# A hybrid flow-matching backbone on eight cores: set-up batches, stores and query evacuations in another order, and attention planned with late conditioning tiles

## The chip, the cores and the metric

One program runs on the 8 cores of one Trainium2 chip, each core on its own share of the batch; no core waits for another. The metric is the device time of the slowest core in microseconds (us), as the median of several executions. PE is the matmul engine (TensorE), DVE VectorE, ACT ScalarE, POOL GpSimd, SP the engine that here only issues DMAs.

## What is computed

Two layers, shared by a context pass over prompts and a denoising step over samples. Each layer, with `h` a norm of `x` that is scaled and shifted by the conditioning:

```
h = rmsnorm(x, norm1_g) * (1.0 + sc1) + sh1
mixed = concat([diff_attention, gqa_attention, ssm_mixer, mla_attention])   # of h @ w_in
x = x + g1 * (mixed @ w_out)
h = rmsnorm(x, norm2_g) * (1.0 + sc2) + sh2
x = x + g2 * (relu(h @ w1) ** 2 @ w2)
```

The six modulations (sh1, sc1, g1, sh2, sc2, g2) are `silu(cond) @ w_ada + b_ada`: 6 x 1024 columns in each layer. Besides the two `y`, the new keys, values and latent vectors of the context and the final SSM states are outputs. Query and key heads are rotated (two products with cosine and sine tables), some are normalised per head. The SSM is a complex diagonal recurrence in two directions, followed by a gated unit.

## The kernel before

**Tiling.** Everything is kept transposed: features on 128 partitions, tokens in three groups g = 0, 1, 2 of 512 columns. Each engine has its own program, written out by hand in order; semaphores join them. What is issued first on an engine runs first, and a wait holds up all that is behind it. SP and POOL issue the DMAs, each in its own order (`sync_program`, `gpsimd_program`).

**Set-up of layer 0.** Four batches j of SSM parameters are built (`BUILD`): DVE makes products in 12 operations (`("prod", j)`, L817 and, as the last, L963); PE transposes and multiplies them (`("tr", j, .)` L998, `("mm", j, .)` L1008 and L1009); ACT copies the transposes (L803); DVE folds the results (`("mm", j, .)`, L817 and L982); POOL makes its own products (L1040 to L1049); SP stores the batch in DRAM with three DMAs (`("out", j)`, L777 to L779). The staging buffers exist once, so DVE's fold, ACT's copy and POOL's products of batch j wait until the store of batch j-1 has landed. Between the batches lie the norms of the three token groups (`dve_h` L672, `act_h` L712) and `early` work of each group: matmuls for the SSM input and the values, ACT's copies (L1188, L1196 to L1198), and SP's stores of values (`sp_early`, L1205, four a group). The copies of group g reuse the staging that the stores of group g-1 read. Rotation tables (`rope`, 2 MB) are loaded by SP at L2331, once `h` of group 2 is done.

**In-projection.** Ten weight tiles (`TILES`: dk0, dk1, gk, ckv, cq6, cq7, gq0, gq1, dq0, dq1) by three groups. `inproj_order` fixes one order of stages for all engines: M the eight matmuls (L1235), RAW a copy of raw keys for a store, T, T0 and UT the rotation products on DVE (L1339, L1340), N the normalised product, COMB the matmuls that join the products, EV the evacuation of the joined result into the query or key buffer. A query evacuation of dq0 or dq1 is four copies of 32 partitions, on ACT (L1321) or on DVE (L1401), as `ev_on_dve` says. Weight tiles pass through a ring of four, filled by POOL (L1427). After tile 5, POOL clears the query buffer (`"zero"`, a memset, L1055) once batch 3's store has landed, since that buffer also holds the batches' staging. Behind this in POOL's order come 16 small DMAs (L1058), a memset of the value buffer (L1441), the past keys and values, masks, and ring tiles 6 to 9. SP stores the raw keys (L1411: RAW number n; n = 5 is dk1 of group 2) and the normalised ones (L1416).

**Attention.** 24 head units in 208 steps: a score step (PE L1488), its exponential (ACT L1522), a PV step (PE L1509). Between them run the SSM (L1575 to L1588 on PE, much of DVE and POOL), the gated unit (L1597), the heads' normalisation, and the conditioning of what comes next: `ada` tile n is 256 KB, loaded by POOL (`adai`, L1736) into one of two buffers, used by PE in eight matmuls of two columns (L730), and its result is copied by DVE (`adac`, L1729). Tile n+2 is loaded when tile n has been used. Layer 0 has 48 such tiles, layer 1 has 32. All these small products of PE share bank 7.

`attention_orders` writes each engine's order ahead of time. It simulates the engines with a fixed cost for each operation (`ada` 0.4, `adac` 0.25, `adai` 0.6, a tile's arrival 6.0 after its issue, 0.2 between dependent operations) and picks by rank whatever can start; `ada` has the lowest rank on PE. The table `ended` gives the times at which what was issued before attention is there: SSM parameters and the first two conditioning tiles. The order that comes out binds the engines; the costs do not. Tiles 0 and 1 are issued at the end of `pool_inproj`.

After attention PE runs the output projection (L1892) of groups 0, 1 and 2, and DVE adds it to x (L1901). For that SP loads x again, 2 MB a group (L1867): group 0 when the SSM is done, group 1 when the gated unit is done, group 2 when attention is done. The MLP follows (L1914, L1924, L1930, L1938, L1947).

Of the kernel before, what the change touches and what calls it, by code (L numbers as in the profile page):

```python
# [276 lines left out]
def attention_orders(ada):  # L277

    work = attention_work(ada)
    ended = {("prm", 0): 14.0, ("prm", 1): 16.0, ("tile", 0): 2.0, ("tile", 1): 3.0}  # L280
    left = {e: [x for x in work if work[x][0] == e] for e in ("pe", "act", "dve", "pool")}
# [89 lines left out]
def _emit(book):  # L371
# [134 lines left out]
    prm = [bfx(i * 7168, 2048) for i in range(2)]  # L506
# [559 lines left out]

    def ev_on_dve(stage, t):
        return stage in ON_DVE or (stage == "EV" and t == "dq1")

# [25 lines left out]
    LASTM = [s for s in ORDER if s[0] == "M"][-1]  # L1095
    LASTV = [s for s in ORDER if s[0] in ("N", "CAST", "T", "T0", "UT") or ev_on_dve(s[0], s[1])][-1]
    LASTA = [s for s in ORDER if s[0] in ("SQ", "RAW", "R") or (s[0] in EVS and not ev_on_dve(s[0], s[1]) and not (s[1] == "gk" and s[2] == 2))][-1]

    def VOUT(l):
# [60 lines left out]
    def ev_key(l, stage, t, g):  # L1160
        return (v_in if ev_on_dve(stage, t) else a_in, (l, stage, t, g))

# [124 lines left out]
    def act_inproj(l):  # L1287
# [3 lines left out]
        for st, t, g in ORDER:  # L1291
# [14 lines left out]
            elif st == "R":  # L1306
# [8 lines left out]
                act.activation(out=ri[n % 2], in_=ri[n % 2], func=AF.Exp, scale=-0.5).then_inc(*a_in.mark((l, "R", t, g)))  # L1315
            elif st in EVS and not ev_on_dve(st, t):
                for w in sACT.new(ev_from(l, st, t, g), *(VOUT(l) if st in ("EVK20", "EVK31") else []),
                                  *([(g_sb, (l, "zero"))] if t in QUERIES else [])):
                    act.wait_ge(*w)
                for dst, src in ev_parts(st, t, g):  # L1320
                    ins = act.copy(dst, src)  # L1321
                ins.then_inc(*a_in.mark((l, st, t, g)))

    def dve_inproj(l):
# [17 lines left out]
        for st, t, g in ORDER:  # L1342
# [49 lines left out]
            elif st == "T":  # L1392
                for w in sDVE.new((v_in, (l, "N", t, g))):
                    dve.wait_ge(*w)
                products(st, t, g, zi[ZNO[t, g] % 2], 2, 3)
            elif st in EVS and ev_on_dve(st, t):
                for w in sDVE.new(ev_from(l, st, t, g), *(VOUT(l) if st == "EVKR" else []),
                                  *([(g_sb, (l, "zero"))] if t in QUERIES else [])):
                    dve.wait_ge(*w)
                for dst, src in ev_parts(st, t, g):  # L1400
                    ins = dve.tensor_copy(dst, src)  # L1401
                ins.then_inc(*v_in.mark((l, st, t, g)))

    def sp_inproj(l):
        for st, t, g in ORDER:
            if st == "RAW":
# [3 lines left out]
                dst, src = (nkr_d[l, :, g, :], raw[n % 2][64:96, :]) if t == "kr" else (ndk_d[l, int(t[2]), :, g, :], raw[n % 2])  # L1410
                sp.dma_start(out=dst, in_=src).then_inc(*d_raw[n % 2].mark((l, n)))  # L1411
            elif st == "N" and t in ("ckv", "gk"):
                n = ZNO[t, g]
# [741 lines left out]
    def vector_program():  # L2155
# [59 lines left out]
        for l in range(2):  # L2215
            if l == 0:
                dve_h("n1", 0, 0)
                built(0, "mm")
                built(1, "prod")
                dve_h("n1", 0, 1)  # L2220
            dve_h("n1", l, 2)
            if l == 0:
                built(1, "mm")
                for j in (2, 3):
                    built(j, "prod")
                    built(j, "mm")
            dve_inproj(l)
# [81 lines left out]
    def sync_program():  # L2309
# [14 lines left out]
        for l in range(2):  # L2324
            sp_early(l, 0)
            if l == 0:
                sp_build(0, ("out", 1))

            for w in sSP.new(h_done("n1", l, 2), *([(d_park, 2)] if l else [])):
                sp.wait_ge(*w)  # L2330
            sp.dma_start(out=rope, in_=rope_d).then_inc(*d_rope.mark(l))  # L2331
            sp_early(l, 1)
            if l == 0:
                sp_build(0, ("out", 2))
            sp_early(l, 2)
            if l == 0:
                sp_build(0, ("out", 3))
            sp_attention(l)
# [220 lines left out]
```

## Time and profile before

| | us |
|---|---|
| median of 3 runs | 1937.8 |
| the three runs | 1926.63, 1937.8, 1987.33 |
| the profiled execution | 1913.55 |
| its span, slowest core | 1912.5 |
| spans of its eight cores | 1895.1 to 1912.5 |
| PE, DVE, ACT, POOL busy | 1588.8, 1069.2, 880.4, 510.9 |

The profile is of one execution, of which the slowest core is shown. Its page gives busy time by engine, the span in slices, the chain of work that ended last, and the costliest groups of instructions. Other views list the instructions in order of time (a row has start, duration, engine, line, operation, tiles, number merged, and in brackets the idle time of that engine before it and what released it), the busy time of each engine in chosen stretches, and the DMA issues with their time to landing. Times are counted from the span's start. Neighbouring rows of one kind are merged.

### The profile page before, as it was taken

Reading aid. Unit: us, or ns where it says so; the run is one execution under the profiler, and the core shown is the slowest. Engines: PE = TensorE matmul, PEld = TensorE weight load, DVE = VectorE, ACT = ScalarE, POOL = GpSimd, SP = SyncE. Lnnn points to the kernel's source line nnn. Section 1 sums busy time; section 2 is a strip of 40 time slices with the busy share of each in tenths; the row PEclk is TensorE's granted clock in tenths of the full one; section 3 lists DMA queues with packets and bytes.
Section 4 is the critical chain, followed back from the end, with each engine's and each line's share of the span. In section 5 each row is a group of like instructions: output and inputs, shape, how many; then the busy total and the mean of one; then the engine's idle time right before and its main releaser. Section 6 shows DMA issues by size and latency. Waiting matters only on the chain.

```text
span 1912.5 us, 25490 instructions; the slowest of 8 cores (1895.1 to 1912.5 us)
## 1 busy us (share of the span) xinstructions
PE 1588.8 (83%) x7766; PEld 714.5 (37%) x7766; DVE 1069.2 (56%) x1965; ACT 880.4 (46%) x1263; POOL 510.9 (27%) x658
## 2 busy tenths in 40 slices
PE   1668668776887999999998777887788999999995
PEld 0343224333233344444443322334332444444442
DVE  6663658994453666565335257699734473242334
ACT  3635468776682432111124466787777431202123
POOL 4255505775111002232310310377710100000000
PEclk9878789998998999999999888899999999999997
DMA  9854614445427152323232840534531502223203
GB/s 172 224 143 115 81 37 85 106 88 84 102 66 147 36 111 45 67 48 86 67 87 105 178 92 0 113 82 91 86 90 45 118 15 45 55 45 78 45 1 132
DMA packets 91108, 163.14 MB, mean 85 GB/s; under 512 B 36336, under 2 KB 55408, under 8 KB 84704
## 3 DMA queue, kind: packets, MB, share of 16 engines
q0 software_dynamic: 37616, 76.11, 25.0%
q1 hardware_dynamic: 53360, 85.40, 13.8%
q8 instruction: 67, 1.10, 0.2%
q14 instruction: 65, 0.53, 0.1%
HBM read 195.55 MB, written 42.01 MB: 124 GB/s over the span
## 4 chain that ended last, share of the span: by engine, by line
PE 55%; DVE 17%; issue 9%; DMA 7%; POOL 5%; ACT 5%; SPq 0%; DVEq 0%; ACTq 0%; POOLq 0%
PE pp L1938 17%; PE pp L1914 16%; PE pp L1488 5%; PE pp L1509 4%; DMA Ur<-wada 4%; PE pp L1892 3%; DVE Qr L817 2%; PE pp L1597 2%; PE pp L1235 2%; DVE Xr L1698 2%; DVE Xr L1635 1%; DVE Xr L1619 1%; PE pp L633 1%; ACT Nr L627 1%; DVE Qr L1401 1%
## 5 line engine op out<-in xcount | busy, mean ns | idle before, releaser
L1522 ACT ACTIVATE Xr<-pp 128x1024 bf16<-128x1024 f32 x416 | 411.2, 1023 | 144.4 <-PE pp L1488 137.8
L1914 PE MATMUL pp<-Hr,Vr 128*128 128x512 bf16 x1536 | 341.5, 383 | 0.0
L1938 PE MATMUL pp<-Kr,Vr 128*128 128x512 bf16 x1536 | 338.0, 382 | 0.0
L1924 ACT ACTIVATE Vr<-pp 128x512 bf16<-128x512 f32 x192 | 114.3, 597 | 442.2 <-PE pp L1914 429.9
L1509 PE MATMUL pp<-Xr,Vr 128*128 128x512 bf16 (+1 forms) x896 | 262.2, 374 | 47.1 <-DVE Xr L1635 47.1
L1488 PE MATMUL pp<-Qr,Kr 128*128 128x512 bf16 (+1 forms) x896 | 258.2, 377 | 31.0 <-DVE Qr L1401 15.8
L1947 DVE SCALAR_TENSOR_TENSOR Xr<-pp,mod_sb,Xr 128x512 f32<-128x512 f32 x192 | 143.1, 750 | 161.7 <-PE pp L1938 160.8
L1914 PEld LDWEIGHTS pp<-Hr,Vr 128*128 128x128 bf16 x1536 | 151.1, 99 | 182.7 <-issue 6.0
L1938 PEld LDWEIGHTS pp<-Kr,Vr 128*128 128x128 bf16 x1536 | 150.8, 98 | 182.4 <-issue 4.7
L1930 DVE TENSOR_TENSOR Kr<-Vr 128x512 bf16<-128x512 bf16 x192 | 90.1, 477 | 192.9 <-ACT Vr L1924 192.8
L1235 PE MATMUL pp<-Hr,Xr 128*128 128x512 bf16 x480 | 130.7, 425 | 21.2 <-DVE Xr L1361 10.7
L1509 PEld LDWEIGHTS pp<-Xr,Vr 128*128 128x128 bf16 x896 | 88.1, 99 | 157.1 <-issue 77.2
L1488 PEld LDWEIGHTS pp<-Qr,Kr 128*128 128x128 bf16 x896 | 74.4, 99 | 150.0 <-issue 130.0
L627 ACT ACTIVATE Nr<-Xr 128x512 bf16<-128x512 f32 x96 | 56.3, 621 | 160.3 <-PE pp L633 141.0
L817 DVE TENSOR_TENSOR Qr<-Qr 128x512 f32<-128x512 f32 (+4 forms) x155 | 98.7, 661 | 10.8 <-ACT Qr L785 6.3
L672 DVE SCALAR_TENSOR_TENSOR Nr<-Xr,mod_sb,Nr 128x512 f32<-128x512 f32 x96 | 71.8, 766 | 58.0 <-ACT Nr L652 48.3
L1736 POOL DMA_DIRECT2D Ur<-wada x80 | 46.0, 575 | 207.3 <-PE pp L730 203.1
L1966 POOL DMA_DIRECT2D Vr<-w x16 | 8.7, 546 | 302.6 <-PE pp L1914 302.0
L1892 PE MATMUL pp<-Hr,Kr 128*128 128x512 bf16 x384 | 86.8, 388 | 1.0 <-DVE Xr L1901 0.6
L1235 PEld LDWEIGHTS pp<-Hr,Xr 128*128 128x128 bf16 x480 | 50.4, 107 | 90.7 <-issue 47.6
L1635 DVE COPY Xr<-pp 64x512 f32<-64x512 f32 x96 | 66.1, 688 | 1.3
L1968 POOL DMA_DIRECT2D Vr<-w x16 | 8.6, 541 | 207.2 <-PE pp L1938 206.0
(215 smaller groups left out, 2036.8 us busy)
## 6 DMA issues: line engine op xcount, KB each, us to landing
Vr<-w POOLq DMA_DIRECT2D x32, 1024.0 KB, 10.4
Ur<-wada POOLq DMA_DIRECT2D x80, 256.0 KB, 4.2
Xr<-xT SPq DMA_DIRECT2D x6, 2048.0 KB, 13.7
Xr<-prm_dr SPq DMA_DIRECT2D x16, 512.0 KB, 4.3
Xr<-tab_dr SPq DMA_DIRECT2D x16, 384.0 KB, 5.0
xpark<-Xr SPq DMA_DIRECT2D x3, 2048.0 KB, 6.5
Xr<-xpark SPq DMA_DIRECT2D x3, 2048.0 KB, 10.3
yT<-Xr SPq DMA_DIRECT2D x3, 2048.0 KB, 6.3
```

The source lines that it names most:

```text
L817: return chain(dve.tensor_tensor(out=out, in0=a, in1=b, op=op), key)
L1235: ins = pe.matmul(bank(b), lhsT=ring[n % RING][:, c, :], rhs=Ht[:, c, g * 512:(g + 1) * 512], start=(c == 0), stop=(c == 7))
L1488: ins = pe.matmul(PP[i % 2][:, at:at + n], lhsT=Kt[:, kt, kc], rhs=Qt[:, g, hs, qc], start=(at % 512 == 0), stop=True, skip_group_check=True)
L1509: ins = pe.matmul(bank(obank(u, e))[:, qc], lhsT=V4[:, vt, h["v"], 64 * e:64 * e + 128], rhs=pT[i % 3][:, at:at + n], start=(k == 0 and j ...
L1522: act.activation(out=pT[i % 3], in_=PP[i % 2][:, :], func=AF.Exp, scale=UNITS[u][1]["sc"]).then_inc(*a_ex.mark((l, i)))
L1635: dve.tensor_copy(Ob[u % 2][here, :], b[here, :]).then_inc(*v_un.mark((l, u, i)))
L1892: ins = pe.matmul(bank(b), lhsT=wo[f][:, c, :], rhs=Ht[:, c, g * 512:(g + 1) * 512], start=(c == 0), stop=(c == 7))
L1914: ins = pe.matmul(bank(b), lhsT=W1V[n % 4][:, c, m0:m0 + 128], rhs=Ht[:, c, g * 512:(g + 1) * 512], start=(c == 0), stop=(c == 7))
L1924: act.activation(out=rl[n % 4], in_=bank(PBANK["w1", l, q, g, j]), func=AF.Relu).then_inc(*a_rl.mark((l, q, g, j)))
L1930: dve.tensor_tensor(out=aT[:, j, g * 512:(g + 1) * 512], in0=rl[n % 4], in1=rl[n % 4], op=MUL).then_inc(*v_w1.mark((l, q, g, j)))
L1938: ins = pe.matmul(bank(b), lhsT=W2V[2 + j // 4][:, j % 4, f * 128:(f + 1) * 128], rhs=aT[:, j, g * 512:(g + 1) * 512], start=(j == 0), sto ...
L1947: dve.scalar_tensor_tensor(out=Xt[:, g, f, :], in0=bank(PBANK["w2", l, q, g, f]), scalar=mod[:, l, 40 + f, cd:cd + 1], in1=Xt[:, g, f, :], ...
```

## The change

Four things change, none of them in what is computed.

1. DVE makes the products of batch 2 before it scales group 2, and those of batch 3 before it folds batch 2.
2. SP loads `rope` before it stores batch 1, stores the values of group 2 before batch 2, and stores batch 3 only after the raw key store n = 5, inside `sp_inproj`.
3. Of the six query evacuations of dq0 and dq1, DVE makes dq0 of group 1 and dq1 of groups 0 and 2, where it made the three of dq1; ACT makes the other three. This holds in both layers.
4. The planner of attention is told that conditioning tiles 0 and 1 arrive at 26 and 27 us of attention, where it was told 2 and 3. They are loaded where they were. All engines' orders in both layers' attention come from this plan.

```diff
@@ def attention_orders(ada):
-    ended = {("prm", 0): 14.0, ("prm", 1): 16.0, ("tile", 0): 2.0, ("tile", 1): 3.0}
+    ended = {("prm", 0): 14.0, ("prm", 1): 16.0, ("tile", 0): 26.0, ("tile", 1): 27.0}
...
-    def ev_on_dve(stage, t):
-        return stage in ON_DVE or (stage == "EV" and t == "dq1")
+    def ev_on_dve(stage, t, g):
+        return stage in ON_DVE or (stage == "EV" and (t, g) in (("dq0", 1), ("dq1", 0), ("dq1", 2)))
...
@@ def sp_inproj(l):
                 sp.dma_start(out=dst, in_=src).then_inc(*d_raw[n % 2].mark((l, n)))
+                if l == 0 and n == 5:
+                    sp_build(0, ("out", 3))
...
@@ def vector_program():
                 built(1, "prod")
                 dve_h("n1", 0, 1)
+                built(2, "prod")
             dve_h("n1", l, 2)
             if l == 0:
                 built(1, "mm")
-                for j in (2, 3):
-                    built(j, "prod")
-                    built(j, "mm")
+                built(3, "prod")
+                built(2, "mm")
+                built(3, "mm")
             dve_inproj(l)
...
@@ def sync_program():
             sp_early(l, 0)
-            if l == 0:
-                sp_build(0, ("out", 1))
 
             for w in sSP.new(h_done("n1", l, 2), *([(d_park, 2)] if l else [])):
                 sp.wait_ge(*w)
             sp.dma_start(out=rope, in_=rope_d).then_inc(*d_rope.mark(l))
+            if l == 0:
+                sp_build(0, ("out", 1))
             sp_early(l, 1)
+            sp_early(l, 2)
             if l == 0:
                 sp_build(0, ("out", 2))
-            sp_early(l, 2)
-            if l == 0:
-                sp_build(0, ("out", 3))
             sp_attention(l)
```

## Rows read from the trace of the kernel before

**Rows 1.** Timelines of three engines, set-up and in-projection: start us, us, engine

```profile
91.60 2.21 DVE L672 SCALAR_TENSOR_TENSOR Nr<-Xr,mod_sb,Nr 128x512 f32<-128x512 f32 x2 [11.08 <-ACT Nr L652]
...
106.92 7.89 DVE L817 TENSOR_TENSOR Qr<-Qr 128x512 f32<-128x512 f32 x11
...
127.52 0.48 ACT L1196 COPY Kr<-pp 128x384 f32<-128x384 f32 x1 [18.87 <-DMA ndgv<-Kr]
...
139.29 1.94 PE L998 MATMUL pp<-Qr 128*128 128x128 f32 x8 [14.07 <-DVE Qr L963]
...
148.57 5.70 PE L1235 MATMUL pp<-Hr,Xr 128*128 128x512 bf16 x16
...
162.93 0.59 ACT L1305 COPY Xr<-pp 128x512 f32<-128x512 f32 x1 [6.69 <-DMA ndk<-Xr]
...
170.76 0.59 ACT L1305 COPY Xr<-pp 128x512 f32<-128x512 f32 x1 [1.69 <-PE pp L1235]
```

**Rows 2.** Timeline of SP's queue: rope load and group 1's value stores

```profile
110.06 0.56 SPq L2331 DMA_DIRECT2D Xr<-rope  x1
110.71 2.08 SPq L1205 DMA_DIRECT2D ndgv<-Kr  x4
```

**Rows 3.** Line L1205, layer 0's twelve value stores

```profile
DMA to landing us min/median/max: 3.0/4.0/16.7
```

**Rows 4.** One stretch: busy us by engine, clock, DMA share, GB/s

```profile
101.00:104.00 3.00, 2.70 (x25) 2.38 (x25) 1.18 (x3) 2.85 (x9) 3.00 (x1) 1.00 0.00 0
```

**Rows 5.** Timeline of POOL: start of batches 2, 3; query memset

```profile
120.98 1.06 POOL L1040 TENSOR_TENSOR Qr<-Qr 128x512 f32<-128x512 f32 x1 [12.98 <-DMA prm_dr<-Qr]
...
138.81 1.14 POOL L1040 TENSOR_TENSOR Qr<-Qr 128x512 f32<-128x512 f32 x1 [4.64 <-DMA prm_dr<-Qr]
...
171.72 10.35 POOL L1055 MEMSET Qr<- 128x12288 f32 x1
```

**Rows 6.** The chain of work: start us, us, what

```profile
215.43 6.68 DMA Xr<-win
...
478.90 13.05 DMA Ur<-wada
```

**Rows 7.** Timelines at the end of layer 0's in-projection

```profile
265.56 0.69 DVE L1339 TENSOR_TENSOR Xr<-pp,Xr 128x512 bf16<-128x512 f32 x1 [2.14 <-PE pp L1235]
...
268.56 8.42 DVE L1401 CAST Qr<-pp 32x512 bf16<-32x512 f32 x12
...
277.66 1.86 PE L1488 MATMUL pp<-Qr,Kr 128*128 128x512 bf16 x4 [7.89 <-DVE Qr L1401]
...
278.76 1.94 ACT L1522 ACTIVATE Xr<-pp 128x1024 bf16<-128x1024 f32 x2 [10.23 <-PE pp L1488]
```

**Rows 8.** Timeline of PE, layer 0's tiles 0, 3 and 8

```profile
281.59 0.40 PE L730 MATMUL pp<-csT_sb,Ur 128*128 128x2 bf16 x8
...
291.78 0.34 PE L730 MATMUL pp<-csT_sb,Ur 128*128 128x2 bf16 x8 [1.52 <-DMA Ur<-wada]
...
323.24 0.34 PE L730 MATMUL pp<-csT_sb,Ur 128*128 128x2 bf16 x8
```

**Rows 9.** Timeline of PE, end of layer 0's attention; layer 1's last tile

```profile
492.10 0.35 PE L730 MATMUL pp<-csT_sb,Ur 128*128 128x2 bf16 x8 [6.18 <-DMA Ur<-wada]
...
583.72 0.92 PE L1509 MATMUL pp<-Xr,Vr 128*128 128x256 bf16 x7 [1.40 <-DVE Xr L1635]
...
586.92 0.35 PE L730 MATMUL pp<-csT_sb,Ur 128*128 128x2 bf16 x8 [2.10 <-DVE mod_sb L1729]
...
593.28 0.35 PE L730 MATMUL pp<-csT_sb,Ur 128*128 128x2 bf16 x8 [3.19 <-DMA Ur<-wada]
593.97 6.33 PE L1892 MATMUL pp<-Hr,Kr 128*128 128x512 bf16 x15 [0.34 <-issue]
...
1398.75 0.34 PE L730 MATMUL pp<-csT_sb,Ur 128*128 128x2 bf16 x8
```

**Rows 10.** Line L1736, all loads of conditioning tiles

```profile
DMA to landing us min/median/max: 3.4/4.2/13.4
```

More of the change, by code:

```diff
@@ L1095, in _emit @@
     LASTM = [s for s in ORDER if s[0] == "M"][-1]
-    LASTV = [s for s in ORDER if s[0] in ("N", "CAST", "T", "T0", "UT") or ev_on_dve(s[0], s[1])][-1]
-    LASTA = [s for s in ORDER if s[0] in ("SQ", "RAW", "R") or (s[0] in EVS and not ev_on_dve(s[0], s[1]) and not (s[1] == "gk" and s[2] == 2))][-1]
+    LASTV = [s for s in ORDER if s[0] in ("N", "CAST", "T", "T0", "UT") or ev_on_dve(*s)][-1]
+    LASTA = [s for s in ORDER if s[0] in ("SQ", "RAW", "R") or (s[0] in EVS and not ev_on_dve(*s) and not (s[1] == "gk" and s[2] == 2))][-1]
     def VOUT(l):
@@ L1160, in ev_key @@
     def ev_key(l, stage, t, g):
-        return (v_in if ev_on_dve(stage, t) else a_in, (l, stage, t, g))
+        return (v_in if ev_on_dve(stage, t, g) else a_in, (l, stage, t, g))
     def pe_early(l, g, parts="uv"):
@@ L1315, in act_inproj @@
                 act.activation(out=ri[n % 2], in_=ri[n % 2], func=AF.Exp, scale=-0.5).then_inc(*a_in.mark((l, "R", t, g)))
-            elif st in EVS and not ev_on_dve(st, t):
+            elif st in EVS and not ev_on_dve(st, t, g):
                 for w in sACT.new(ev_from(l, st, t, g), *(VOUT(l) if st in ("EVK20", "EVK31") else []),
@@ L1395, in dve_inproj @@
                 products(st, t, g, zi[ZNO[t, g] % 2], 2, 3)
-            elif st in EVS and ev_on_dve(st, t):
+            elif st in EVS and ev_on_dve(st, t, g):
                 for w in sDVE.new(ev_from(l, st, t, g), *(VOUT(l) if st == "EVKR" else []),
```

## Prediction

> **What bounds the kernel now.** One core stands for all; the times are those of the slowest. The page's chain of work is 55% PE, most of it the MLP's matmuls, which the change does not touch. So I read the timelines, engine by engine, from the set-up of layer 0 through its in-projection, then the last evacuations ahead of attention, then the small conditioning matmuls (L730) inside attention. Three stretches matter.
>
> *Set-up and in-projection of layer 0, 80 to 278 us.* PE's first in-projection matmul starts at 148.57, after 14.07 us of waiting for DVE's products of batch 3 (L963) and that batch's own matmuls [rows 1]. DVE had been idle 11.08 us before 91.60, when ACT's r of group 2 came. ACT stood 18.87 us, until 127.52, for the value stores of group 1 [rows 1]. Those were issued at 110.71, right behind the 2 MB rope load of 110.06 [rows 2], and one took 16.7 us where the median is 4.0 [rows 3]. POOL's products wait for the store of the batch before, 12.98 us until 120.98 and 4.64 us until 138.81 [rows 5]. ACT waits 6.69 us, until 162.93, for the first key store. What sets the end is POOL: its 10.35 us memset of the query buffer starts at 171.72 [rows 5], everything behind it is issued in order, and ring tile 6 goes out at 215.43 and lands 6.68 us later; the chain of work runs through it [rows 6].
>
> *Last evacuations.* DVE ends the stage with 12 copies from 268.56 to 276.98, while ACT idles 10.23 us; the first score starts at 277.66. Before 265.56 DVE had been idle 2.14 us [rows 7].
>
> *Conditioning tiles.* Layer 0's attention carries 48 tiles of L730, layer 1's 32. Two buffers serve them, so tile n+2 is issued only after tile n is used. In layer 0 this chain, not the attention, comes last: PV work is done by 584.64, the last tiles start at 586.92, 589.7 and 593.28, and only at 593.97 does the output projection begin. In layer 1 the last tile starts at 1398.75, nearly a hundred us ahead of the last PV: there the chain has slack [rows 9].
>
> **The change, part by part.**
>
> *DVE's batches.* Products of batch 2 (12 operations) move ahead of group 2's scaling. Eleven of such a batch take 7.89 us [rows 1] and the twelfth 0.7: 8.6. They start at 80.5 and end near 90, inside the 11.08 us of idle time: 0. Without that cover they would cost 8.6. Batch 3's products take the freed place at 106.92 to 115.6. PE's work of batch 2 then follows group 2's early tiles without a wait. Its batch 3 now waits for ACT's copies of batch 2; these stand behind ACT's 3.6 us of early copies, and those wait for the stores of group 1.
>
> *SP's order.* Rope goes out at about 102, when ACT's h of group 2 is done, not at 110.06. The DMA engines are idle from 101 to 104 [rows 4] and still at 106, so the same bytes end some 4.5 us sooner: group 1's stores at 123, not 127.5. ACT copies until 126.7, then batch 2's pieces until 127.9; PE does batch 3 from 127.4 in the 9.3 us that it takes now (139.29 to 148.57 [rows 1]) and starts the in-projection near 137. DVE and ACT still wait for batch 2's store, which hangs on POOL: batch 1's store lands at 120.8, POOL works until 138.81 - 4.64 = 134.2, the store lands at 138.8, all as now. DVE then needs some 4 us for batch 3 and begins the in-projection at 143, about 10 us sooner.
>
> Batch 3's store no longer stands ahead of the key stores: the first one follows its copy at about 141, and ACT's wait of 6.69 us shrinks to about 1. The third key copy comes near 145.5 and the sixth 8.4 us later, as now (162.93 to the end of the one at 170.76 [rows 1]): 154. But batch 3's store is now queued on SP behind the sixth key store (n == 5), and behind it wait POOL's memset, 16 small DMAs, the past keys and values and tiles 6 to 9. POOL's own batch 3, 13.2 us like batch 2, ends at 152. So: key copy 154 to 155, key store and three issues until 157, landing 3.5 to 4.8, memset at about 160.7 and not 171.72. PE, ACT and DVE would be ready 17 us sooner (11.8 and most of 6.69), but tile 6 is issued 43.7 us after the memset's start, as now; the gain is POOL's: **-11**. Bounds: -17 if the memset lies off the path, -6 if both landings are 2 to 3 us late.
>
> A rule of the Trainium skill (DMA: Bandwidth & Descriptors, Queues, rings and completion order) speaks against this part: each DMA engine consumes the descriptors of one queue's ring in order. The trace agrees: group 1's stores, issued behind rope, took 16.7 us [rows 2, 3]. By this rule batch 1's store, now issued behind rope and not ahead of it, lands later; the first rival below works out from rows what that would do.
>
> *Evacuations.* DVE keeps three of the query evacuations of four copies (8.42 / 3 = 2.8 us each [rows 7]), but one, dq0 of group 1, comes early enough to fill the 2.14 us of idle time, and ACT, idle at the end, takes dq1 of group 1. DVE: dq0 1 from 263.4 to 266.2, the two rotations until 268.8, then two evacuations until 274.4 instead of 276.98; ACT's dq1 1 ends near 272. **-2.6 in each layer, -5.2**; bounds -1 and -2.8 in each.
>
> *The planner.* Tiles 0 and 1 land during the in-projection, long before attention; the plan now calls them due at 26 and 27 us, not at 2 and 3. From the first score at 277.66, the present tiles start at +3.9, +5.4, +11.4, +14.1, +24.9, +26.8, +31.8, +43.7 and +45.6 (the first and last of these nine in [rows 8]). The new first two can't be planned before +26; they take places between +26 and +32, and the next two, which the planner prices at over 7 us later, the places at +43.7 and +45.6. From there both plans have two tiles under way at the same times, and the places are set by bank 7 and POOL, so the new order runs on with **five tiles fewer done**. I see nothing that would win them back. Gain: the 1.52 us wait at 291.78 [rows 8], **-1.5** (0 if something else stops there).
>
> Loss in layer 0: nine tiles, not four, stand behind the last PV. The last two gaps average 3.2 us (593.28 - 586.92, over two [rows 9]), the last three 2.9; I take 3.1: 5 x 3.1 = +15.5. Nothing covers it: the output projection is queued on PE behind the last tile, and DVE's scale behind its copy. And the reload of group 2 (2 MB) starts about 6 us after the last PV, now in the midst of this chain. Beside such a reload the tile issued at 478.90 took 13.05 us to land [rows 6], against a median of 4.2 [rows 10]; I add 4 us. Together **+19.5**, bounds 12 and 26. POOL's weight chunks come behind the last tile and are needed only after some 40 us of output projection: 0.
>
> Loss in layer 1: 32 tiles now reach up to the places of numbers 32 to 36 of layer 0, where the first reload runs and layer 0 pays 6.18 us at 492.10 [rows 9]; layer 1 has no tile there now. **+4**, bounds 0 and 6.2.
>
> Sum: -11 - 5.2 - 1.5 + 19.5 + 4 = **+5.8 us**. Against the profiled execution's own 1913.55 us (span 1912.5) this gives 1919.4; the median of the three runs is 24 us above that execution, so on its scale 1937.8 + 5.8 = **1944**. Gains at their least with losses at their most, and the reverse, give +24 and -12: own range 1926 to 1962.
>
> **The rivals.**
>
> *Rope ahead of batch 1's store (1949 to 1955).* If that store lands with everything else of its queue, at 127.5 and not at 120.8, POOL's batches shift by 6.7, batch 2's store lands at 145.5, DVE begins at 149.5 and the memset at 166. The gain of 11 becomes 5.5: sum +11.3, 1949. If group 1's stores don't come sooner either, nothing of the 11 is left: +16.8, 1955. For it: POOL waited 12.98 us for this store even though it went ahead of rope [rows 5]. Against it: 4 us of idle DMA time that rope now uses. Chance 0.2.
>
> *The conditioning chain doesn't lengthen (1920).* If the planner wins its five tiles back, or the DMAs land them with time to spare, -11 - 5.2 - 1.5 = -17.7 is left: 1920. For it: over the attention as a whole a tile is used every 6 us, while the plan could turn round a pair in some 7.4. Against it: what holds them is bank 7 and POOL, as busy after the change. Chance 0.25.
>
> *Slower by over 2% (1978).* One mechanism: every pair behind the last PV lands as the tile of 478.90 did. Nine tiles are 4.5 pairs of 13.05 + 0.9 us (the tile's own matmuls and the issue), 63 us, against 9 now: +54, and with the other terms, -13.7, +40. It decides from a landing of about 13 us for every pair on; two tiles issued beside the second reload took 8.4 and 6.9. Chance 0.04.
>
> *The set-up gains all 17 us (1938).* The memset lies off the path: -17 and not -11, -0.2 in sum. Against it: tile 6 is on the chain of work now [rows 6], and it would have to leave it. Chance 0.06.
>
> That leaves 0.45 for the forecast. About 2%, 38 us, is what a measurement of this kernel can tell from no change. Only the slower rival crosses it; faster would need the short chain, all of the 17 us and more still. So 0.03 faster, 0.92 within, 0.05 slower. The range must hold the short-chain and the rope case and the scatter of medians on top (the runs before lie at 1926.63, 1937.8 and 1987.33): 1908 to 1962.
>
> **What would show it.** Right: rope issued near 102; no wait of 14 us at L998; first L1235 near 137; the memset (L1055) near 161 and tile 6 still on the chain; first score near 264; DVE's last run of L1401 with 8 copies; L730 first near +26, and in layer 0 nine of them behind the last PV, the output projection some 24 to 28 us behind it; a new wait of L730 for its DMA in layer 1 beside the first reload. Wrong: L730 in layer 0's end as now, a memset later than 166, PE waiting for something other than tile 6 late in the in-projection, or another wait in the opening of attention in place of the 1.52 us.

## The result, and the profile after

| | before | after |
|---|---|---|
| median, us (20 runs each) | 1924.4 | 1934.4 |
| span of the profiled execution, slowest core | 1912.5 | 1931.3 |
| PE, DVE, ACT, POOL busy | 1588.8, 1069.2, 880.4, 510.9 | 1604.5, 1083.0, 879.8, 507.4 |

The ratio of the times is **1.0059 (95% interval 1.0041 to 1.0076)**: the change costs some 11 us. The forecast was +5.8 us on a median of 1937.8; with more runs the kernel before has a lower median. The ratios leave out executions in which one die ran longer at a lower granted clock (two of the 20 in each column), and the profile of e2 below is of such an execution: its cores 4 to 7, the undisturbed die, give 268.1, 312.5 and 294.3 us where its row has 269.2, 313.0 and 294.7. Sign and total were near, but the parts that made them were not. I divide each core's span at the first score matmul of each attention and at the first matmul of the output projection behind it, and take the mean over the eight cores of the profile:

| us, mean of 8 cores | before | after | difference | forecast |
|---|---|---|---|---|
| start to first score, layer 0 | 275.5 | 268.3 | -7.2 | -13.6 |
| attention, layer 0 | 312.6 | 321.5 | +8.9 | +18 |
| to the first score of layer 1 | 601.6 | 597.5 | -4.1 | -2.6 |
| attention, layer 1 | 296.3 | 316.6 | +20.3 | +4 |
| to the end | 418.1 | 418.1 | 0 | 0 |

The differences add up to 17.9 us here, against 11 by the ratio: these are two single executions. Within one execution the cores differ by some 3 us (standard deviation) at the first score and by 1 to 5 in an attention, so a difference of two means below some 3 us says little; e9 below has the change's own set-up, and its first score comes at 270.6 where the change has 268.3. The largest term is one that I had put at 4. (Lines behind L1411 moved down by two with the change: L1490 is the score matmul, L1511 the PV matmul, L1524 the exponential, L1738 the tile load, L1894 the output projection.)

**Set-up.** SP's queue after the change, core 0 (start, us, engine, line, tiles):

```profile
102.88 0.34 SPq L2332 DMA_DIRECT2D Xr<-rope  x1
107.62 0.38 SPq L777 DMA_DIRECT2D prm_dr<-Qr  x1
...
136.32 0.38 SPq L777 DMA_DIRECT2D prm_dr<-Qr  x1
...
144.43 18.77 SPq L1411 DMA_DIRECT2D ndk<-Xr  x6
163.39 0.38 SPq L777 DMA_DIRECT2D prm_dr<-Qr  x1
```

POOL, same core:

```profile
123.78 1.06 POOL L1040 TENSOR_TENSOR Qr<-Qr 128x512 f32<-128x512 f32 x1 [13.81 <-DMA prm_dr<-Qr]
...
142.85 1.06 POOL L1040 TENSOR_TENSOR Qr<-Qr 128x512 f32<-128x512 f32 x1 [6.63 <-DMA prm_dr<-Qr]
...
153.78 1.49 POOL L1049 TENSOR_SCALAR Qr<-Qr 64x512 bf16<-64x512 f32 x1 [0.15 <-POOL Qr L1049]
...
170.77 10.34 POOL L1055 MEMSET Qr<- 128x12288 f32 x1 [7.64 <-DMA prm_dr<-Qr]
```

PE, same core:

```profile
137.86 2.74 PE L1235 MATMUL pp<-Hr,Xr 128*128 128x512 bf16 x6
...
221.94 3.57 PE L1235 MATMUL pp<-Hr,Xr 128*128 128x512 bf16 x8 [9.32 <-DMA Xr<-win]
...
274.52 1.28 PE L1490 MATMUL pp<-Qr,Kr 128*128 128x512 bf16 x4 [4.49 <-DVE Qr L1401]
```

Against [rows 1, 2, 5], rope goes out 7 us sooner and PE begins the in-projection 11 us sooner, but POOL's batches each start some 3 to 4 us later, and the memset at 170.8 hardly before its old 171.7. POOL had ended its batch 3 at 155.3; SP issued the store only at 163.4, behind the sixth key store, and POOL's own wait for it was 7.64 us. PE then stands 9.3 us for ring tile 6. The mean over the cores is kinder: batches 2 and 3 start at 120.6 and 138.8 (118.1 and 136.1 before), the memset at 165.4 (170.5 before, 160.7 forecast).

**The end of the in-projection**, DVE, went as planned against [rows 7]:

```profile
263.03 2.79 DVE L1401 CAST Qr<-pp 32x512 bf16<-32x512 f32 x4
...
268.25 5.60 DVE L1401 CAST Qr<-pp 32x512 bf16<-32x512 f32 x8
```

**Attention.** PE, some of the conditioning tiles in layer 0 and layer 1, and the end of layer 0's attention:

```profile
303.32 0.34 PE L730 MATMUL pp<-csT_sb,Ur 128*128 128x2 bf16 x8 [1.05 <-DVE Xr L1688]
...
481.94 0.35 PE L730 MATMUL pp<-csT_sb,Ur 128*128 128x2 bf16 x8 [13.63 <-DMA Ur<-wada]
...
595.45 0.93 PE L1511 MATMUL pp<-Xr,Vr 128*128 128x256 bf16 x7 [1.40 <-DVE Xr L1637]
596.21 0.34 PE L730 MATMUL pp<-csT_sb,Ur 128*128 128x2 bf16 x8
596.50 3.83 PE L1894 MATMUL pp<-Hr,Kr 128*128 128x512 bf16 x17
...
1400.45 0.35 PE L730 MATMUL pp<-csT_sb,Ur 128*128 128x2 bf16 x8 [11.14 <-DMA Ur<-wada]
...
1407.43 0.34 PE L730 MATMUL pp<-csT_sb,Ur 128*128 128x2 bf16 x8 [3.19 <-DMA Ur<-wada]
```

One tile, not nine, stands behind the last PV, and the output projection follows the PV at once. The tail of [rows 9] is gone, and yet the attention is longer, since the last PV itself comes later. Both layers have a wait of 11 to 14 us, nearly at one place. The kernel before waited there too, but less. Its PE, core 3, in layer 0 and layer 1:

```profile
469.22 0.35 PE L730 MATMUL pp<-csT_sb,Ur 128*128 128x2 bf16 x8 [7.87 <-DMA Ur<-wada]
...
1387.40 0.35 PE L730 MATMUL pp<-csT_sb,Ur 128*128 128x2 bf16 x8 [5.11 <-DMA Ur<-wada]
```

The tile of 1387.40 was loaded by POOL at 1376.65, behind six of the eight weight chunks:

```profile
1372.67 3.22 POOL L1806 DMA_DIRECT2D Kr<-wout  x6 [1.80 <-issue]
...
1376.65 0.59 POOL L1736 DMA_DIRECT2D Ur<-wada  x1
```

What is in flight there after the change, on SP's queue in layer 1:

```profile
1382.90 1.09 SPq L1851 DMA_DIRECT2D Xr<-y_dr  x2
1384.03 0.68 SPq L1855 DMA_DIRECT2D nst<-Nr  x1
1384.75 0.49 SPq L1869 DMA_DIRECT2D Xr<-xpark  x1
```

and on POOL's:

```profile
1380.12 1.60 POOL L1808 DMA_DIRECT2D Kr<-wout  x3 [1.81 <-PE pp L1490]
1382.29 1.05 POOL L1808 DMA_DIRECT2D Kr<-wout  x2 [0.56 <-issue]
1383.33 0.55 POOL L1738 DMA_DIRECT2D Ur<-wada  x1
1383.85 1.61 POOL L1808 DMA_DIRECT2D Kr<-wout  x3
```

The tile load of 1383.33 stands behind five of the output projection's eight weight chunks (256 KB each), and 1.4 us later the 2 MB reload of group 0 goes out on the other queue. Before the change the reload of layer 1 went out behind that tile, on SP's queue of core 3:

```profile
1398.83 0.43 SPq L1867 DMA_DIRECT2D Xr<-xpark  x1
```

In the mean over the cores it now goes out 187 us into the attention and not 200, while the last weight chunk goes out at 188 and not 184. The reload waits for the SSM's end, and the planner had moved that forward: by its own costs the SSM's last gate ends at 170.9 us of the attention and no longer at 183.5. The stretches around the wait (PE, PE loads, DVE, ACT, POOL busy, clock, DMA share, GB/s):

```profile
1395.00:1400.00 5.00, 0.00 (x0) 0.00 (x0) 0.00 (x0) 0.00 (x0) 0.00 (x0) 0.50 1.07 362
1400.00:1405.00 5.00, 3.79 (x16) 1.26 (x16) 0.22 (x1) 2.05 (x2) 1.87 (x2) 0.50 1.05 259
```

PE had been idle since 1389.3; its granted clock is 0.50 of full, the 1.2 GHz level, when it starts again.

A second loss lies earlier. The exponentials of L1522, one for each step, from 80 to 130 us behind layer 1's first score (stretch, length, ACT busy with them, their number, clock, DMA share, GB/s), before, core 3:

```profile
1278.80:1328.80 50.00, 34.83 (x36) 1.00 0.41 94
```

and after, core 0:

```profile
1276.40:1326.40 50.00, 23.73 (x24) 0.80 0.34 72
```

12 steps fewer in 50 us, at a clock of 0.80, while DVE is busy 46 us of the 50 in both kernels. The next 55 us win four back (42 against 38). From 185 to 245 us, where the DMA wait lies, it is 28 against 40.

### The profile page after: what moved, and what is told of

Same layout as the page of the kernel before. It is cut to its first block, busy times and chain, and to the rows that moved or that the text cites. A ratio compares the mean times of both kernels' runs of the same rounds, so it can differ in the third digit from the quotient of the medians.

```text
span 1931.3 us, 25510 instructions; the slowest of 8 cores (1912.8 to 1931.3 us)
## 1 busy us (share of the span) xinstructions
PE 1604.5 (83%) x7766; PEld 715.4 (37%) x7766; DVE 1083.0 (56%) x1965; ACT 879.8 (46%) x1263; POOL 507.4 (26%) x658
## 3 DMA queue, kind: packets, MB, share of 16 engines
q1 hardware_dynamic: 53360, 85.40, 13.6%
## 4 chain that ended last, share of the span: by engine, by line
PE 58%; DVE 18%; issue 8%; DMA 6%; ACT 5%; POOL 4%; DVEq 0%; SPq 0%; ACTq 0%; POOLq 0%
PE pp L1940 17%; PE pp L1916 17%; PE pp L1490 5%; PE pp L1511 5%; PE pp L1894 4%; DMA Ur<-wada 3%; DVE Qr L817 2%; PE pp L1599 2%; PE pp L1235 2%; DVE Xr L1621 2%; DVE Xr L1700 2%; DVE Xr L1637 1%; DMA prm_dr<-Qr 1%; PE pp L633 1%; ACT Nr L627 1%
## 5 line engine op out<-in xcount | busy, mean ns | idle before, releaser
L1524 ACT ACTIVATE Xr<-pp 128x1024 bf16<-128x1024 f32 x416 | 412.1, 1023 | 171.2 <-PE pp L1490 167.0
L1511 PE MATMUL pp<-Xr,Vr 128*128 128x512 bf16 (+1 forms) x896 | 269.9, 383 | 43.6 <-DVE Xr L1637 43.6
L1490 PE MATMUL pp<-Qr,Kr 128*128 128x512 bf16 (+1 forms) x896 | 263.5, 383 | 24.6 <-ACT Xr L1524 13.7
L1235 PE MATMUL pp<-Hr,Xr 128*128 128x512 bf16 x480 | 135.8, 437 | 29.9 <-DVE Xr L1361 10.5
L1511 PEld LDWEIGHTS pp<-Xr,Vr 128*128 128x128 bf16 x896 | 89.7, 101 | 161.3 <-issue 84.8
L1490 PEld LDWEIGHTS pp<-Qr,Kr 128*128 128x128 bf16 x896 | 74.9, 101 | 150.2 <-issue 134.1
L627 ACT ACTIVATE Nr<-Xr 128x512 bf16<-128x512 f32 x96 | 56.3, 621 | 148.8 <-PE pp L633 140.8
L1235 PEld LDWEIGHTS pp<-Hr,Xr 128*128 128x128 bf16 x480 | 51.5, 109 | 102.9 <-issue 62.6
L1894 PE MATMUL pp<-Hr,Kr 128*128 128x512 bf16 x384 | 85.1, 383 | 0.1
L1968 POOL DMA_DIRECT2D Vr<-w x16 | 8.7, 546 | 290.7 <-PE pp L1916 290.1
L1738 POOL DMA_DIRECT2D Ur<-wada x80 | 46.0, 577 | 144.7 <-PE pp L730 134.9
L1753 POOL TENSOR_TENSOR Xr<-Xr 128x384 f32<-128x384 f32 x32 | 35.6, 1112 | 169.4 <-DVE Xr L1688 169.1
L730 PE MATMUL pp<-csT_sb,Ur 128*128 128x2 bf16 x640 | 27.3, 163 | 48.2 <-DMA Ur<-wada 31.3
```

Source lines behind the costliest of these rows:

```text
L627: act.activation(out=sq_buf(tag, l, c), in_=Xt[:, g, c, :], func=AF.Square).then_inc(*a_sq.mark(n))
L1235: ins = pe.matmul(bank(b), lhsT=ring[n % RING][:, c, :], rhs=Ht[:, c, g * 512:(g + 1) * 512], start=(c == 0), stop=(c == 7))
L1490: ins = pe.matmul(PP[i % 2][:, at:at + n], lhsT=Kt[:, kt, kc], rhs=Qt[:, g, hs, qc], start=(at % 512 == 0), stop=True, skip_group_check=True)
L1511: ins = pe.matmul(bank(obank(u, e))[:, qc], lhsT=V4[:, vt, h["v"], 64 * e:64 * e + 128], rhs=pT[i % 3][:, at:at + n], start=(k == 0 and j ...
L1524: act.activation(out=pT[i % 3], in_=PP[i % 2][:, :], func=AF.Exp, scale=UNITS[u][1]["sc"]).then_inc(*a_ex.mark((l, i)))
L1894: ins = pe.matmul(bank(b), lhsT=wo[f][:, c, :], rhs=Ht[:, c, g * 512:(g + 1) * 512], start=(c == 0), stop=(c == 7))
```

## The experiments

Each was timed against the kernel before; 1% is 19 us. "Attention 0" and "1" are the stages of the table above.

| run | first score | attention 0 | attention 1 | ratio to before (95%) |
|---|---|---|---|---|
| before | 275.5 | 312.6 | 296.3 | 1 |
| the change | 268.3 | 321.5 | 316.6 | 1.0059 (1.0041 to 1.0076) |
| e1 planner alone | 274.3 | 322.6 | 315.7 | 1.0132 (1.0111 to 1.0153) |
| e2 planner undone | 269.2 | 313.0 | 294.7 | 0.9915 (0.9893 to 0.9937) |
| e3 due 12 | 269.9 | 327.8 | 300.5 | 1.0059 (1.0037 to 1.0081) |
| e4 due 14 | 267.4 | 316.8 | 306.8 | 1.0011 (0.9996 to 1.0026) |
| e5 reload late | 268.5 | 315.7 | 308.8 | 1.0003 (0.9990 to 1.0016) |
| e6 evacuations alone | 273.7 | 310.5 | 294.6 | 0.9950 (0.9930 to 0.9970) |
| e7 e2 + store at 2 | 262.6 | 311.7 | 294.4 | 0.9885 (0.9865 to 0.9906) |
| e8 e7 + reload late | 262.8 | 303.1 | 295.6 | 0.9866 (0.9845 to 0.9887) |
| e9 e5 + chunks late | 270.6 | 302.5 | 297.2 | 0.9876 (0.9852 to 0.9900) |
| e10 e8 + chunks late | 261.3 | 302.9 | 286.6 | 0.9805 (0.9786 to 0.9824) |
| e11 e8, rope behind | 263.3 | 304.1 | 295.1 | 0.9861 (0.9838 to 0.9885) |
| e12 e10, layer 1 due 40 | 263.1 | 303.5 | 281.1 | 0.9780 (0.9752 to 0.9808) |

### e1 and e2: the planner alone, and all but the planner

```diff
-    ended = {("prm", 0): 14.0, ("prm", 1): 16.0, ("tile", 0): 2.0, ("tile", 1): 3.0}
+    ended = {("prm", 0): 14.0, ("prm", 1): 16.0, ("tile", 0): 26.0, ("tile", 1): 27.0}
```

This is e1, on the kernel before; e2 is its reverse, on the changed kernel.

> The kernel before, with only the planner's two due times changed to 26 and 27. Means over the cores of the two profiles so far: attention of layer 0 took 312.6 us before and 321.5 after, that of layer 1 296.3 and 316.6. Theory A (the planner's new order makes both attentions longer, and nothing else does): attention of layer 0 near 321, of layer 1 near 316, the first score where it was (mean 275.5), and 20 to 29 us slower than before. Rival B (the attentions are longer because the rest of the change shifted them against the DMAs or the clock): both attentions within 3 us of before, no more than 5 us slower.

> The changed kernel with the planner's due times back at 2 and 3: the set-up, the stores and the evacuations alone. Theory A: attention near 312 and 296 us, first score at the changed kernel's 268 (mean), 10 to 14 us faster than before. Rival B: the attentions stay near 321 and 316, and it is as slow as the changed kernel.

e1 is 25 us slower than before, e2 16 us faster (0.85%, a little more than expected), and their sum is the change within the intervals. Both attentions grow with the planner's edit alone and are short without it: theory A, that the planner makes both attentions longer and nothing else does, holds, rival B falls.

### e3 and e4: due times 12 and 14

> The changed kernel with due times 12 and 13. By the planner's own costs this leaves the scan chain where it was before the change (its last gate at 183 us of the plan, 171 with 26 and 27), but starts the first tiles at 13 us and leaves seven tiles behind the last PV in layer 0, where the plan of before has four. Theory A1 (what costs is that the scan chain is pulled ahead, into a stretch where DVE has no room, and that its end then meets the weight loads): layer 1's attention near 296, layer 0's near 320, for three more tiles behind the last PV; 3 to 10 us faster than the changed kernel. Rival A2 (what costs is that the tiles start late): layer 1's attention between 305 and 317.

> The changed kernel with due times 14 and 15, two us later than in the run with 12 and 13. The plan flips to the other order: scan chain done at 171.7 us of the plan and not at 183.2, two tiles behind the last PV and not seven. Theory A1: layer 1's attention 310 to 317 as in the changed kernel, 15 to 20 us longer than with 12 and 13, although the tiles start only about 10 us later. Rival A2: within 5 us of the run with 12 and 13.

The edit is the same line with 12.0 and 13.0, and with 14.0 and 15.0. In layer 1 the step is there (300.5 against 306.8), but it is 6 us, not 15 to 20: A1 had the sign and not the size, and A2's bound of 5 is passed only just. That two us more in a due time tip the plan into the other order follows from the planner's costs, and layer 1 is longer with it; that this alone explains the 20 us is not shown. The run with 12 is as slow as the change and not 3 to 10 us faster, for layer 0 takes 327.8 us where A1 had 320. There it shows what I had forecast for the change. PE of its slowest core, the end of layer 0's attention:

```profile
571.86 0.92 PE L1511 MATMUL pp<-Xr,Vr 128*128 128x256 bf16 x7 [1.40 <-DVE Xr L1637]
572.62 0.34 PE L730 MATMUL pp<-csT_sb,Ur 128*128 128x2 bf16 x8
...
591.99 0.35 PE L730 MATMUL pp<-csT_sb,Ur 128*128 128x2 bf16 x8 [10.12 <-DMA Ur<-wada]
593.86 0.35 PE L730 MATMUL pp<-csT_sb,Ur 128*128 128x2 bf16 x8 [1.51 <-DMA Ur<-wada]
604.19 0.35 PE L730 MATMUL pp<-csT_sb,Ur 128*128 128x2 bf16 x8 [9.98 <-DMA Ur<-wada]
605.12 1.49 PE L1894 MATMUL pp<-Hr,Kr 128*128 128x512 bf16 x3 [0.57 <-issue]
```

The output projection starts 33 us behind the last PV, with seven tiles there. The last reload goes out at 579.46, and behind it single tiles wait 10 us.

### e5: the reload of group 0 later

```diff
-                for w in sSP.new((g_ax, (l, "yg", 7))):
+                for w in sSP.new((g_ax, (l, "yg", 7)), (v_ax, (l, "zout", 0, 0))):
```

> The changed kernel (due times 26 and 27); the only edit is that the reload of group 0 (2 MB) waits for the first z output of the attention too, so that it goes out some tens of us later, behind the output projection's weight chunks and not among them. In the changed kernel's profile the one L730 tile at that place waited 13.63 us in layer 0 and 11.14 us in layer 1, with the reload issued 1.4 us behind that tile's load. Theory C (the collision of reload, weight chunks and tile makes this wait): it falls to 5 us or less in each layer, attention 7 to 12 us shorter in each, 14 to 22 us faster than the changed kernel. Rival D (the eight weight chunks alone hold the tile): the wait shrinks by less than 3 us, time within 6 us of the changed kernel. If C holds in full, what is left of the longer attention (some 1 to 2 us in layer 0, 10 in layer 1) is the order's own: PE waiting for a DVE that is full between 80 and 130 us of each attention.

SP's queue in layer 1, core 7:

```profile
1413.08 0.32 SPq L1869 DMA_DIRECT2D Xr<-xpark  x1
```

and PE's tile:

```profile
1388.23 0.35 PE L730 MATMUL pp<-csT_sb,Ur 128*128 128x2 bf16 x8 [9.07 <-DMA Ur<-wada]
```

The reload goes out 25 us behind this tile and no longer beside it, yet the tile still waits 9.1 us, and 8.7 in layer 0 (11.1 and 13.6 before). The attentions shrink by 5.8 and 7.8 us, the time by 11 us: less than C asked and more than D allows. The reload is one part of the collision.

### e9 and e10: the weight chunks later as well

```diff
-            put(("wo", f), "pool", 0.6, [("score", LAST_LATENT)], 3)
+            put(("wo", f), "pool", 0.6, [("score", LAST_LATENT), ("ada", 31)], 3)
```

> The changed kernel (due times 26 and 27) with the late reload of group 0, and the output projection's eight weight chunks planned behind tile 31 on POOL as well. With the late reload alone the tile at that place still waited 8.7 us in layer 0 and 9.1 us in layer 1, with six to eight chunks issued just ahead of it; layer 1's attention took 308.8 us in the mean over the cores, against 294.7 with the old due times. Theory D (the chunks are the other half of the collision): the wait falls under 3 us, layer 1's attention to 299 to 303, layer 0's from 315.7 to about 308 to 311, 8 to 16 us faster than with the late reload alone. What then is left above 294.7, some 5 to 8 us, is the order's own. Rival G (the order itself, DVE and its bank, costs all that is left): the wait goes, but the attention stays within 3 us of 308.8.

> As the best version so far (old due times, store behind the third key store, late reload of group 0), with the chunks planned behind tile 31. There the tile beside the chunks waited 6.8 us in layer 0 and 6.5 us in layer 1. Theory D: these waits fall under 2 us, 5 us less in each attention (303 and 296 now), 6 to 12 us faster. Rival (layer 0's chunks now stand among tiles 32 to 36 and hold those, and in layer 1 DVE and not the tile sets the pace there): within 3 us of the best version.

POOL's timeline in layer 1 of e9, core 7, where all eight chunks now go out behind the last tile:

```profile
1391.16 4.24 POOL L1808 DMA_DIRECT2D Kr<-wout  x8
```

No tile waits for its DMA at the old places; the two waits of 9.1 and 3.5 us in layer 1 and of 8.7 and 2.75 in layer 0 are gone. Their sum is 24 us, and so is the step in time, 0.9876 against 1.0003. That is more than D's 8 to 16; layer 0's 302.5 is below its 308 to 311 and layer 1's 297.2 below its 299 to 303. With the new due times the planner's orders of PE, ACT and DVE are the same with and without this edit, so it moves the chunks alone. So the whole collision (e5 and e9 together) costs the changed kernel 19 us in layer 0 and 19.4 in layer 1.

With the old due times the same edit (e10 against e8) gives 9 us in layer 1 and nothing in layer 0. There the rival held: PE waits 3.79 us for a tile beside the chunks' new place and about 3 us for each of the last three. The time is 0.6% lower, 12 us, at the upper end of D's 6 to 12; the intervals don't touch. The 9 us are not the chunks' alone, though: with the old due times the planner answers this edit in layer 1 with another order of PE, ACT and DVE as well, whose last PV stands at 278.7 and not at 280.7 by its own costs. No run takes the two apart.

e9 and e10 also show what the new order costs by itself: with the collision gone from both, layer 1 takes 297.2 against 286.6 us, 10.6 us, and layer 0 the same in both (302.5 and 302.9). Some 2 of the 10.6 may be what e10's other order gained. In e9's layer 1 the stretch from 80 to 130 us has 26 exponentials, as poor as in the change (24), and e10's 34. The same view, e9, core 7:

```profile
1258.20:1308.20 50.00, 25.23 (x26) 0.86 0.35 75
```

and e10, core 6:

```profile
1255.70:1305.70 50.00, 33.21 (x34) 0.93 0.42 87
```

### e6: the evacuations alone

```diff
-        return stage in ON_DVE or (stage == "EV" and t == "dq1")
+        return stage in ON_DVE or (stage == "EV" and (t, g) in (("dq0", 1), ("dq1", 0), ("dq1", 2)))
```

> The kernel before, with the new choice of query evacuations alone. The forecast said 2.6 us in each layer, 5.2 in all. Right: DVE's last run of copies has 8 and not 12, PE's wait ahead of each first score 4.5 and not 7.9 us, 3 to 6 us faster than before. Rival (ACT's added copy delays the first exponentials or the scores by as much): the same wait, but the first score no earlier, less than 1.5 us.

DVE's last run has 8 copies and PE's wait ahead of the first score is 4.50 us, not 7.89, a difference of 3.4 and not 2.6 in each layer. The time is 9.6 us lower, with an interval from 5.8 to 13.4: the term was right in kind, its size above the forecast's 5.2. From e2 and e6, the set-up and the stores alone are worth 0.35%, 6.7 us, with some 6 us to either side, which alone doesn't exclude the forecast's 11; their first scores, 273.7 and 269.2 in the mean, put it at 4.5.

### e7 and e8: batch 3's store behind the third key store

Both are e2 with this edit, e8 with e5's as well.

```diff
-                if l == 0 and n == 5:
+                if l == 0 and n == 2:
```

> The changed kernel with the planner's due times back at 2 and 3, and SP's store of batch 3 behind the third key store, not behind the sixth. In the changed kernel's profile POOL ended its batch 3 at 155.3, SP issued the store at 163.4 behind the sixth key store, it landed at 170.7, and the memset of the query buffer started at 170.8; in the kernel before it started at 171.7 because the ring tile queued ahead of it waited for PE. Theory E (SP's place for this store now sets the memset, and the memset still sets ring tile 6): memset near 163.2, PE's wait of 9.3 us for tile 6 shrinks to about 2, first score 6 to 7.5 us earlier, as much faster than the run with the planner undone. Rival F (something else stands just behind): memset at 163, first score less than 2 us earlier.

> As the run with the store behind the third key store, and the reload of group 0 also waits for the first z output. With the old due times the tile at the reload waits 3 to 7.9 us in each layer. Theory C and E: 6 to 7.5 us from the store, and 2 to 6 us more from the later reload: 8 to 13 us faster than the run with the planner undone. Rival: the reload moves the same collision onto later tiles (group 0 meets group 1's reload and the chain of tiles behind the last PV), and nothing comes of it.

POOL and PE of core 2, first in e2:

```profile
169.56 10.35 POOL L1055 MEMSET Qr<- 128x12288 f32 x1 [7.43 <-DMA prm_dr<-Qr]
```

and PE:

```profile
220.16 1.44 PE L1235 MATMUL pp<-Hr,Xr 128*128 128x512 bf16 x3 [9.94 <-DMA Xr<-win]
```

In e7, POOL:

```profile
162.87 10.34 POOL L1055 MEMSET Qr<- 128x12288 f32 x1 [0.95 <-DMA prm_dr<-Qr]
```

and PE:

```profile
213.31 1.01 PE L1235 MATMUL pp<-Hr,Xr 128*128 128x512 bf16 x2 [2.35 <-DMA Xr<-win]
```

Theory E holds step by step: memset 6.7 us sooner, tile 6 waited for 2.35 us, first score 6.6 us sooner in the mean (269.2 to 262.6). In time it is 0.3%, 6 us, where the intervals still overlap a little. e8 against e2 is 0.5%, 9 us, within its 8 to 13. Its later reload takes 8.6 us from layer 0 and nothing from layer 1, where the tile beside the chunks still waits 6.5 us; the time of e8 against e7 is not resolved (0.2%, the intervals overlap).

### e11: rope behind batch 1's store

> As the best version so far, with rope issued behind batch 1's store again, as in the kernel before. In the changed kernel that store was issued at 107.6 to 108.6, behind rope, and landed at 123.7; in the kernel before, ahead of rope, at 120.8. Theory H (each store waits for what its queue already carries): batch 1's store back near 120.8, POOL's memset about 3 us earlier, but group 1's value stores land near 127 and not 124, so that PE starts the in-projection some 3 to 4 us later; the first score within 2 us of the best version's, since the memset and PE pull in opposite directions. Rival I (only the bytes in flight count, not the order): the store lands later than 122, nothing is gained on POOL, and the first score comes 2 to 5 us later.

`sp_build(0, ("out", 1))` goes back ahead of the wait for `h` of group 2. Means over the cores, e8 and e11: POOL's batch 2, which starts when batch 1's store has landed, 120.6 and 119.7; ACT's copies behind group 1's value stores 121.0 and 127.6; first in-projection matmul 134.9 and 141.5, memset 160.9 and 160.6, first score 262.8 and 263.3. H's outcome at the first score holds and rival I falls, but not by H's steps: the store gains 0.9 us and the memset 0.3, where H asked 3. PE's start moved by 6.6 us and nothing came of it, since the memset did not move.

### e12: layer 1's tiles due at 40

```diff
-    ended = {("prm", 0): 14.0, ("prm", 1): 16.0, ("tile", 0): 2.0, ("tile", 1): 3.0}
+    ended = {("prm", 0): 14.0, ("prm", 1): 16.0, ("tile", 0): 2.0 if ada == 48 else 40.0, ("tile", 1): 3.0 if ada == 48 else 41.0}
```

> As the best version so far (old due times, store behind the third key store, late reload, chunks behind tile 31), with the due times of layer 1 alone at 40 and 41. By the planner's own costs this order ends its last PV at 275.9 us and not at 278.7, although the tiles start 37 us later. Theory J (the planner's own end ranks two orders, once the DMA collisions are out of the way): layer 1's attention 1 to 5 us shorter than the 287 us of the best version, layer 0 unchanged. Rival K (the planner's end doesn't rank them; with the late order of 26 and 27 it said 4 us more and, without the collisions, layer 1 took 10 us more): layer 1's attention 3 to 12 us longer.

Layer 1 takes 281.1 us in the mean (279.7 to 283.0) against 286.6 (284.4 to 291.3), 5.5 less; J holds, a little beyond its range, though the planner promised 2.8. In time e12 and e10 are not resolved from each other (0.9780 and 0.9805, intervals overlap). e12's median of 1874.7 is the lowest of all: 2.2% below the kernel before.

## Why the prediction came out near, point by point

- **Rope, PE's start, evacuations.** Right: rope at 102.9 (102 forecast), no 14 us wait of L998 for DVE, first L1235 at 137.9 (137 forecast), last run of 8 copies. The last term was mis-sized: 3.4 us of PE's wait in each layer, not 2.6.
- **"Memset at about 160.7 ... -11."** This step failed. It assumed batch 1's store to land at 120.8 "all as now", and the key copies to end at 154. The store, now behind rope, landed at 123.8, batch 2's at 142.8 and not 138.8, DVE then took 6 us for batch 3 and not 4 and began the in-projection at 148.8 and not 143, and the sixth key copy came at 162.2. The store of batch 3, queued behind it, left at 163.4 with POOL idle 7.6 us. So the rival of rope ahead of batch 1's store held in part: +2.5 us in the mean, not 6.7, and group 1's stores did come 4 us sooner. Of the 2.5, e11 gives back 0.9 with rope behind; where the rest comes from is open. What I missed is that the place behind n = 5 gives each delay of the key copies on to POOL. Worth 4.5 us at the first score (e6 and e2), 6.7 by the times, not 11; e7 shows another 6 lying there.
- **"Five tiles fewer done ... nothing that would win them back."** Wrong, and with it the +19.5. The plan is greedy: a tile that can't start leaves its place to something else, and every later choice differs. By the planner's own costs, which I could have run through for the new due times and did not, the order of before with four tiles behind its last PV becomes one with one tile behind it, an SSM that ends 12.6 us sooner, and a last PV at 284.2, not 279.3. I took the old order as fixed and slid tiles in it. With due time 12 that reading is right (e3), with 26 it is not. The rival that the chain doesn't lengthen had this step right, and its time (1920) wrong. What lengthened layer 0 by 8.9 us in the tail's place is the collision: it costs the new order 19 us (321.5 to 302.5), the old one 9.7 at most (312.6 to 302.9), and without it the two orders take the same.
- **"+4, bounds 0 and 6.2" for layer 1.** The mechanism, a tile waiting beside the reload, is there, but the size was taken from the old meeting of the two, and the weight chunks, beside which the tile of 1387.40 already waited 5.11 us, were left out. In the new order chunks, tile and reload come within 5 us. By e5 and e9 this collision costs 19.4 us (316.6 to 297.2), where the old order paid up to 9 by e10: some 10 of the 20.3 us. The order itself costs the other 10.6, for which the forecast had no term. (19.4 + 10.6 - 9 = 21, against 20.3 measured.)
- **The opening's 1.52 us** are gone, but L730 now waits for DVE 0.7 to 2.3 us at a time, six times up to 385.3 on core 0, 6.9 us in all.

That the total was near was luck. A loss in layer 0 put 9 us too high made up for part of two errors of the other sign: a loss in layer 1 put 16 us too low and a gain in set-up put 4 to 6 us too high.

What stays open is why PE makes so few steps from 80 to 130 us in the new order. Half of it is the plan's own: by the planner's costs 29 exponentials start there, against 35 in the old order; measured are 24 against 36 (core 0 and core 3). DVE is full in both kernels, and its scans are longer over the new attention (below). PE's granted clock is 0.80 there and not 1.00; whether that is a cause of the fewer steps or follows from PE's pauses is not shown. No run takes these apart.

## To carry to other kernels

Where a planner writes the order, never slide operations in the old order by hand: run the planner's own costs with the new input, then look in the new order for what now starts together, above all the transfers, which its costs do not see. An event moved forward moves every DMA that waits for it; spread what lands in the same 20 us before judging the order by its time. And a DMA issue put behind a chain of small stores in one queue inherits every delay of that chain; put it at the last store that is sure to be early.

## What the runs showed of the hardware

**A DVE scan that meets a POOL operation can take as long as that.** The 32 scans of one shape in layer 1's attention last from 0.45 to 1.6 us each. After the change (core 0) nine of them overlap no POOL operation, and these take 0.45 to 0.48 us; the other 23 take 0.84 in the mean. Before it (core 3) 14 overlap none, and the other 18 take 0.71. Their group over the whole attention (count, busy us, mean ns, idle before), before and after:

```profile
L1698 DVE TENSOR_TENSOR_SCAN Xr<-Nr,ginit_sb,Xr 128x128 f32<-128x128 f32 x32 | 19.3, 603 | 0.8 <-POOL Xr L1751 0.6
```

and

```profile
L1700 DVE TENSOR_TENSOR_SCAN Xr<-Nr,ginit_sb,Xr 128x128 f32<-128x128 f32 x32 | 23.4, 732 | 0.2
```

One such meeting after the change, on DVE:

```profile
1298.67 0.49 DVE L1700 TENSOR_TENSOR_SCAN Xr<-Nr,ginit_sb,Xr 128x128 f32<-128x128 f32 x1
...
1299.27 1.15 DVE L1700 TENSOR_TENSOR_SCAN Xr<-Nr,ginit_sb,Xr 128x128 f32<-128x128 f32 x1
```

and on POOL:

```profile
1298.61 0.36 POOL L1775 TENSOR_SCALAR Xr<-Xr,role_sb 128x6 bf16<-128x6 bf16 x1
...
1299.11 1.03 POOL L1801 TENSOR_TENSOR Xr<-Xr,yt_sb 128x384 bf16<-128x384 f32 x1
```

The scan takes 0.49 us beside POOL's small operation and 1.15 beside its product of 1.03. An order can thus cost DVE time without a single operation more: 4.1 us over the attention. The Trainium skill (SBUF — State Buffer, SBUF: two separate sides) says that one pair of ports is an exclusive lock between a DVE operation with two SBUF inputs and a GpSimd operation that reads SBUF: whichever starts first has it for its whole instruction, and the other is blocked. The trace agrees for the scan of 1299.27, which begins behind the product and ends 0.28 us after it. At the scan of 1298.67, which began behind a POOL operation of 0.36 us, hardly anything of a wait is seen.

**A small load behind larger traffic waits several times its usual time.** Behind five chunks on POOL's queue, with the reload on SP's, a tile of 256 KB took some 17 us from issue to use (1383.33 to 1400.45), where the median landing of such a tile is 4.3 us; without the reload 15 (1373.18 to 1388.23); in e9, with neither, PE did not wait for one there. The Trainium skill (DMA: Bandwidth & Descriptors, Queues, rings and completion order) has each DMA engine take turns between queues by packets. By that the reload on the other queue would slow the tile. The step from e5 to the change agrees in sign (a wait of 6.9 against 10.1 us in layer 1, mean over the cores), but the queue's own chunks weighed more.
